# Three small stages of a mixing layer as plain float32 matmuls instead of split products

### What is the reference?

```python
xn = rmsnorm(x, g_mix)
z = xn @ w_in                      # b, c, h (384 each), u_f (256), u_p (384)
y_a = b_gate * conv(c_gate * h)
f = real(fft2(u_f, over tokens and the 64 channels of a head, ortho))
y_b = f @ w_f                      # per head, 64x64
y_c = (window_mean(u_p) - u_p) @ w_p * scale    # per group, 96x96
x = x + concat(y_a, y_b, y_c) @ w_out
x = x + (silu(xn2 @ w1) * (xn2 @ w3)) @ w2      # xn2 = rmsnorm(x, g_ffn)
out = rmsnorm(x, g_final)
```

### What was edited?

The Fourier projection, the pool mixing and the spectrum mixing call `nc.tensor.matmul` once on float32 tiles, without split operands. The splits of the Fourier weights, the pool weights, the turned spectrum, the pooled values, the joined mixing matrix and the turned-back spectrum go, or become one plain copy out of PSUM (the turned spectrum by ScalarE and VectorE, the mixing matrix by ScalarE). The matmuls read the weights where the load put them. The second Fourier weight is loaded ahead of the `x_own` load, and the order of the loads behind it shifts; `g_ffn`, whose place the pool weights now use, is loaded when the pooling is done.

```diff
 NW = len(STREAM)
-SPLITS = [[i + 2] for i in range(NF)] + [[10, 11], [12, 13]]
-REST = range(14, NW)
+SPLITS = [[i + 2] for i in range(NF)] + [[10], [11]]
+REST = range(NZ + 3, NW)
+SPLIT = [n for n in range(NW) if STREAM[n][0] in ("z", "out")]
 RAW_A, RAW_B = 3, 4
...
-POOL_LO = [n for n in range(NW) if STREAM[n] in (("z", 0), ("z", 4), ("z", 6), ("z", 8), ("four", 0), ("out", 1),
+POOL_LO = [n for n in range(NW) if STREAM[n] in (("z", 0), ("z", 4), ("z", 6), ("z", 8), ("out", 1),
                                                 ("out", 2), ("out", 5))]
...
         sp.dma_start(tab[:, :, :, :], t["turn"].to_broadcast([P, 4, 2, P])).then_inc(tab_ld, 16)
-        for n in range(NF, REST[0] - 1):
+        for n in range(NF, NZ + 2):
             w_load(n)
...
         sp.wait_ge(abg, 2)
-        out0 = REST[1]
+        out0 = REST[0]
         w_load(out0)
-        w_load(REST[0] - 1)
         w_load(out0 + 1)
-        w_load(REST[0])
+        w_load(STREAM.index(("mix", 0)))
         for n in range(out0 + 2, NW - 2):
...
         w13_load(2)
-        sp.wait_ge(u_mm, 1)
+        sp.wait_ge(p_mm, CT)
         sp.dma_start(g_ffn[:, :], t["g_ffn"].to_broadcast([P, D])).then_inc(gffn_ld, 16)
...
         def w_split(n):
-            act.wait_ge(w_ld[RAW_SLOT[n]], 16 * (before_in_slot(n)[0] + 1))
+            act.wait_ge(*w_landed(n))
             kind, i = STREAM[n]
...
                 act.wait_ge(z_mm, i - 1)
-            elif kind == "four":
-                act.wait_ge(dft_mm, NF)
             elif kind == "out":
...
-        def at_split(side):
-            act.wait_ge(ab_tr, side + 1)
-            if side == 0:
-                act.wait_ge(dft_mm, NF)
-            nc.scalar.activation(at_hi[:, :, side, :], turned(2 * side), ACT.Copy).then_inc(ath, 1)
+        def at_tokens():
+            act.wait_ge(dft_mm, NF)
+            act.wait_ge(ab_tr, 1)
+            nc.scalar.activation(at[:, :, 0, :], turned(0), ACT.Copy).then_inc(at_tok, 1)
...
                 act.wait_ge(mix_mm, 1)
-                nc.scalar.activation(mix_hi[:, :, :, :], mix_ps, ACT.Copy).then_inc(mix_h, 1)
+                nc.scalar.activation(mix[:, :, :, :], mix_ps, ACT.Copy).then_inc(mix_set, 1)
             if Z[i + 1][0] != HZ:
                 z_out(i + 1)
-            if i >= NF:
-                at_split(i - NF)
-            for n in SPLITS[i][1:]:
-                w_split(n)
             if i == NF:
-                act.wait_ge(pr_done, 1)
-                nc.scalar.activation(pr_hi[:, :, :], pr[:, :, :], ACT.Copy).then_inc(prh, 1)
+                at_tokens()
         z_out(STEPS)
-        for n in REST[:4]:
+        for n in REST[:3]:
             w_split(n)
...
             nc.scalar.activation(ys_hi[:, 5 + o, :], yp_ps(o), ACT.Copy, scale=pscale[:, o:o + 1]).then_inc(ysp_h, 1)
-        w_split(REST[4])
-        act.wait_ge(ab_done, 2)
-        nc.scalar.activation(ab_hi[:, :, :, :], ab[:, :, :, :], ACT.Copy).then_inc(abh, 1)
-        for n in REST[5:8]:
+        for n in REST[3:7]:
             w_split(n)
...
-        def at_split(side):
-            dve.wait_ge(ath, side + 1)
-            split_lo(at_lo[:, :, side, :], turned(2 * side), at_hi[:, :, side, :]).then_inc(atl, 1)
+        def at_mirrors():
+            dve.wait_ge(dft_mm, NF)
+            dve.wait_ge(ab_tr, 2)
+            nc.vector.tensor_copy(at[:, :, 1, :], turned(2)).then_inc(at_mir, 1)
...
                 z_out(i + 1)
-            if i == 0:
-                dve.wait_ge(mix_h, 1)
-                split_lo(mix_lo[:, :, :, :], mix_ps, mix_hi[:, :, :, :]).then_inc(mix_l, 1)
             if not u_first:
                 z_out(i + 1)
-            if i >= NF:
-                at_split(i - NF)
-            for n in SPLITS[i][1:]:
-                w_split(n)
             if i == NF:
-                dve.wait_ge(prh, 1)
-                split_lo(pr_lo[:, :, :], pr[:, :, :], pr_hi[:, :, :]).then_inc(prl, 1)
-        w_split(REST[0])
+                at_mirrors()
         z_out(NZ - 1)
         conv_lo(CT - 1)
-        w_split(REST[1])
+        w_split(REST[0])
         turn_back()
...
                                            ).then_inc(ysp_l, 1)
-        dve.wait_ge(abh, 1)
-        split_lo(ab_lo[:, :, :, :], ab[:, :, :, :], ab_hi[:, :, :, :]).then_inc(abl, 1)
-        for n in REST[2:-1]:
+        for n in REST[1:-1]:
             if n not in POOL_LO:
...
-        for c in range(FC):
-            pe.wait_ge(*w_done(STREAM.index(("four", c))))
-        pe.wait_ge(atl, 2)
+        four = [STREAM.index(("four", c)) for c in range(FC)]
+        for n in four:
+            pe.wait_ge(*w_landed(n))
+        pe.wait_ge(at_tok, 1)
+        pe.wait_ge(at_mir, 1)
         for c in range(FC):
             for k in range(KT):
-                ins = product(ps[:, 0, c * 2 * P:(c + 1) * 2 * P], (wf_hi[c][:, k, :], wf_lo[c][:, k, :]),
-                              (at_hi[:, k, :, :].rearrange("p a t -> p (a t)"),
-                               at_lo[:, k, :, :].rearrange("p a t -> p (a t)")), k == 0, k == KT - 1)
+                ins = nc.tensor.matmul(ps[:, 0, c * 2 * P:(c + 1) * 2 * P], w_blocks(four[c])[:, k, :],
+                                       at[:, k, :, :].rearrange("p a t -> p (a t)"), start=(k == 0), stop=(k == KT - 1))
         ins.then_inc(u_mm, 1)
-        pe.wait_ge(prl, 1)
-        pe.wait_ge(*w_done(STREAM.index(("mix", 0))))
+        pe.wait_ge(pr_done, 1)
+        pooling = STREAM.index(("mix", 0))
+        pe.wait_ge(*w_landed(pooling))
         for o in range(CT):
...
             for n in blocks:
-                i = POOL_BLOCKS[n][0]
-                ins = product(yp_ps(o), (wp_hi[:, n, :], wp_lo[:, n, :]), (pr_hi[:, i, :], pr_lo[:, i, :]),
-                              n == blocks[0], n == blocks[-1])
+                ins = nc.tensor.matmul(yp_ps(o), w_blocks(pooling)[:, n, :], pr[:, POOL_BLOCKS[n][0], :],
+                                       start=(n == blocks[0]), stop=(n == blocks[-1]))
             ins.then_inc(p_mm, 1)
...
             out_part(n, conv, True, False)
-        pe.wait_ge(abl, 1)
+        pe.wait_ge(ab_done, 2)
         for c in range(FC):
             for q in range(2):
-                ins = product(yf_ps[:, c, :], (mix_hi[:, c, q, :], mix_lo[:, c, q, :]),
-                              (ab_hi[:, c, q, :], ab_lo[:, c, q, :]), q == 0, q == 1)
+                ins = nc.tensor.matmul(yf_ps[:, c, :], mix[:, c, q, :], ab[:, c, q, :], start=(q == 0), stop=(q == 1))
         ins.then_inc(yf_mm, 1)
...
         for i in range(CT, 2 * CT):
```

More of the change, by code:

```diff
@@ L138, in program @@
     (ident, wconv, pscale, half_eps, ss_e, rs_e, ss_f, rs_f, ss_n, rs_n, ss_o, rs_o, invcnt, tab,
-     mix_hi, mix_lo, wp_hi, wp_lo, junk) = place(
+     mix, junk) = place(
         nc, AT_SMALL, ("ident", [P, P]), ("wconv", [P, CT, 3]), ("pscale", [P, CT]), ("half_eps", [P, 4]),
@@ L142, in program @@
         ("rs_n", [P, 2]), ("ss_o", [P, 2, 2]), ("rs_o", [P, 2]),
-        ("invcnt", [P, CT, EXT]), ("tab", [P, 4, 2, P]), *pair("mix", [P, FC, 2, P]),
-        *pair("wp", [P, len(POOL_BLOCKS), P]), ("junk", [P, 2, D], BF16))
+        ("invcnt", [P, CT, EXT]), ("tab", [P, 4, 2, P]), ("mix", [P, FC, 2, P]),
+        ("junk", [P, 2, D], BF16))
     minus_half, eps = half_eps[:, 0:2], half_eps[:, 2:4]
@@ L152, in program @@
                            for n, at in enumerate((7, 6, 5, 4, 3, 2, 1, 0))])
-    wf_hi, wf_lo = zip(*[place(nc, AT_FOLD + 8 * K * (1 + n), *pair(f"wfour{n}", [P, KT, P])) for n in range(FC)])
     trig_hi, trig_lo = place(nc, AT_TRIG, *pair("trig", [P, NF, 2, P]))
     trig_raw, dft, wf = place(nc, AT_Z, ("trig_raw", [P, NF, 2, P]), ("dft", [P, 2, P]), ("wf", [P, FC, P]))
-    at_hi, at_lo = place(nc, AT_TRIG, *pair("at", [P, KT, 2, P]))
+    (at,) = place(nc, AT_TRIG, ("at", [P, KT, 2, P]))
     x_ext, g_b = place(nc, AT_EXT, ("x_ext", [P, ET, D]), ("g_b", [P, D]))
@@ L160, in program @@
     xT_hi, xT_lo = place(nc, AT_XT, *pair("xT", [P, KT, EXT]))
-    fa, fb, ab, ab_hi, ab_lo = place(nc, AT_XT, ("fa", [P, FC, 2, P]), ("fb", [P, FC, 2, P]),
-                                     ("ab", [P, FC, 2, OWN]), *pair("ab", [P, FC, 2, OWN]))
+    fa, fb, ab = place(nc, AT_XT, ("fa", [P, FC, 2, P]), ("fb", [P, FC, 2, P]),
+                                     ("ab", [P, FC, 2, OWN]))
     w_raw_a, w_hi, w_lo = place(nc, AT_W, ("w_raw_a", [P, RAW_A, D]), *pair("w", [P, 2, KT, P]))
     (w_raw_b,) = place(nc, AT_EXT, ("w_raw_b", [P, RAW_B, D]))
-    pr, pr_hi, pr_lo, c_sb, u, X, yc = place(
-        nc, AT_Z, ("pr", [P, CT, OWN]), *pair("pr", [P, CT, OWN]), ("c_sb", [P, CW]), ("u", [P, CW]),
+    (pr,) = place(nc, AT_Z, ("pr", [P, CT, OWN]))
+    c_sb, u, X, yc = place(
+        nc, AT_Z + 9 * K, ("c_sb", [P, CW]), ("u", [P, CW]),
         ("X", [P, BW]), ("yc", [P, 2, OWN]))
@@ L195, in program @@
         m.sem(f"fold_{n}") for n in ("ms", "rs", "scaled", "sum", "hi", "lo", "mm"))
```

(19 more changed lines are left out.)

### What does the profiler show before the change?

The page is one execution under the profiler, slowest core; times in us unless marked ns, Lnnn a source line. Parts: engine busy times, 40 slices in busy tenths (PEclk is TensorE's granted clock), DMA queues, the critical chain, the costliest instruction groups (busy, mean ns, idle before and its releaser), DMA issues.

```text
span 357.5 us, 4239 instructions; the slowest of 8 cores (345.7 to 357.5 us)
## 1 busy us (share of the span) xinstructions
PE 317.4 (89%) x1657; PEld 278.6 (78%) x1657; DVE 235.5 (66%) x243; ACT 177.8 (50%) x258; POOL 89.5 (25%) x73
## 2 busy tenths in 40 slices
PE   0468966996997799999999999999999999999991
PEld 0367855995997788799888888888888888888881
DVE  0458988999982996636665556656666656665335
ACT  2566875671453536216664445555444454544323
POOL 1537699879961520210000000000000000000002
PEclk9998998687788868888888889999999999999997
DMA  7999744821168098383444444444555555520003
GB/s 170 315 347 293 234 163 176 266 84 64 47 221 255 2 308 338 142 274 115 176 177 178 176 176 178 177 179 180 184 196 212 198 204 202 200 72 0 2 0 117
DMA packets 13892, 62.55 MB, mean 175 GB/s; under 512 B 1792, under 2 KB 2176, under 8 KB 10032
## 3 DMA queue, kind: packets, MB, share of 16 engines
q1 hardware_dynamic: 13872, 62.28, 49.8%
HBM read 61.22 MB, written 1.05 MB: 174 GB/s over the span
## 4 chain that ended last, share of the span: by engine, by line
PE 60%; DVE 16%; DMA 8%; POOL 7%; ACT 4%; issue 3%; SPq 0%; DVEq 0%; POOLq 0%; ACTq 0%
PE ps L970 25%; PE ps L972 12%; PE ps L273 7%; PE ps L274 7%; PE ps L275 7%; DVE fold_lo L269 4%; DVE fold_e L711 3%; DMA w_raw_a<-in_wp 3%; DMA x_ext<-in_x_ext 3%; DMA g_ffn<-in_g_ffn 2%; ACT junk L506 2%; DVE wo_lo L269 2%; POOL xfold L418 2%; DVE xfold L711 1%; POOL rs_f L405 1%
## 5 line engine op out<-in xcount | busy, mean ns | idle before, releaser
L970 PE MATMUL ps<-xf,w_hi 128*128 128x512 f32 (+1 forms) x384 | 134.1, 400 | 0.0
L269 DVE TENSOR_TENSOR w_lo<-w_raw,w_hi 128x2048 fp32r<-128x2048 f32 (+1 forms) x44 | 77.4, 1758 | 44.3 <-ACT w_hi L596 32.7
L972 PE MATMUL ps<-xf,w_lo 128*128 128x256 f32 (+1 forms) x384 | 106.5, 277 | 0.0
L970 PEld LDWEIGHTS ps<-xf,w_hi 128*128 128x128 f32 x384 | 76.4, 199 | 14.6
L972 PEld LDWEIGHTS ps<-xf,w_lo 128*128 128x128 f32 x384 | 77.0, 201 | 0.9
L410 POOL TENSOR_TENSOR ss_o<-ss_o 128x1 f32<-128x1 f32 x2 | 0.8, 380 | 194.2 <-ACT junk L506 194.2
L672 ACT ACTIVATE g<-ps 128x256 f32<-128x256 f32 x44 | 16.5, 377 | 55.4 <-PE ps L972 55.4
L588 ACT ACTIVATE w_hi<-w_raw 128x2048 fp32r<-128x2048 f32 x22 | 41.8, 1902 | 1.1 <-DMA w_raw<-in_w 1.1
L273 PE MATMUL ps<-w_hi,h_hi 128*128 128x512 f32 x88 | 35.4, 402 | 0.0
L274 PE MATMUL ps<-w_lo,h_hi 128*128 128x512 f32 x88 | 35.3, 401 | 0.0
L275 PE MATMUL ps<-w_hi,h_lo 128*128 128x512 f32 x88 | 35.1, 399 | 0.0
(11 more groups left out here) (123 smaller groups left out, 540.7 us busy)
## 6 DMA issues: line engine op xcount, KB each, us to landing
w_raw<-in_w SPq DMA_DIRECT2D x22, 1024.0 KB, 5.7
w_raw<-in_w SPq DMA_DIRECT2D x22, 512.0 KB, 3.3
xfold<-in_x_fold SPq DMA_DIRECT2D x8, 1024.0 KB, 10.4
w_raw_a<-in_wz SPq DMA_DIRECT2D x12, 512.0 KB, 8.6
w_raw_b<-in_wo SPq DMA_DIRECT2D x8, 512.0 KB, 7.0
x_ext<-in_x_ext SPq DMA_DIRECT2D x2, 512.0 KB, 6.3
w_raw_a<-in_wfour SPq DMA_DIRECT2D x2, 512.0 KB, 5.9
xm<-in_x_own SPq DMA_DIRECT2D x1, 1024.0 KB, 7.4
```

The costliest lines, as they stand in the source:

```text
L269: return nc.vector.tensor_tensor(out, whole, hi.bitcast(F32), ALU.subtract)
L970: nc.tensor.matmul(out.rearrange("p n q t -> p (n q t)"), w13_hi[f % 3][:, w, k, :], xf[:, k, n, :, :].rearrange("p n q t -> p (n q t)"), ...
L972: ins = nc.tensor.matmul(out[:, :, 0, :], w13_lo[f % 3][:, w, k, :], xf[:, k, n, 0, :], start=False, stop=(k == KT - 1))
```

### How fast was the old version?

| | before |
|---|---|
| time, median of 3 runs (lowest to highest) | 363.82 us (363.66 to 364.41) |
| span of the profiled execution, slowest core (core 1) | 357.5 us |
| spans of the eight cores | 345.7 to 357.5 us |
| granted TensorE clock, core 1; cores 5 and 6 | 0.895; 0.967 and 0.974 |
| TensorE busy | 317.4 us (89%) |
| VectorE, ScalarE, GpSimd busy | 235.5, 177.8, 89.5 us |
| share of TensorE in the chain that ended last | 60% |
| TensorE busy between 109 and 150 us, core 1 | 36.45 of 41 us |
| the same, cores 5 and 6 | 32.41 and 31.89 of 41 us |
| granted clock there, core 1; cores 5 and 6 for most of it | 0.81; 1.00 |

### What was expected?

TensorE's own work and its waits were taken to bound the kernel in turn around the change. Terms of +3.1 (passes), -4.4 (stops), -1.2 (transfers) and -0.3 (VectorE split) gave -2.8 us: 361.0 us, 80% between 358.6 and 363.4.

### Did it help?

Change in run time: +0.48%.

| | before | after |
|---|---|---|
| time, median of 19 runs each (lowest to highest) | 364.12 us (363.04 to 365.40) | 365.72 us (364.13 to 370.61) |
| ratio after to before | | 1.0048, 95% interval 1.0029 to 1.0067 |
| span of the profiled execution, slowest core | 357.5 us (core 1) | 363.9 us (core 1) |
| TensorE busy, core 1 | 317.4 us | 321.9 us |
| VectorE, ScalarE, GpSimd busy, core 1 | 235.5, 177.8, 89.5 us | 225.8, 173.7, 87.4 us |

The change makes the kernel slower by 1.6 us. The ratio is taken over the executions in the faster of two states alone, so it is not quite the quotient of the medians. The two profiled spans differ by 6.4 us, which is not the change's size: in the execution profiled before, six cores ran at nearly full clock, and in the one after all eight were held down for a long stretch.

The account below looks back on a forecast made before the run.

Parts of the forecast that it names:

- the transfers gain as well: Behind the stops, output-weight loads and g_ffn come about 4 us sooner, no new wait following; -1.2 us in the sum.
- The added passes: Plain float32 products in Fourier projection, pooling and spectrum mixing add 0.1 us each; 27 products, 2.7 to 3.5 us in all.
- The price of a product: A plain float32 product of 256 columns takes about 0.4 us at full clock, nearer 0.5 at core 1's 0.81.
- The two stops: TensorE's core 1 waits for split Fourier weights (2.31 us) and an output weight's low half (2.08 us) go: 4.4 us won.
- The strongest way to the other side: Core 1 is TensorE-bound at 0.81 clock, stops only move to output-weight loads, added passes stay: 365.5 us; slower given 0.07.
- keep its length: The feed-forward part, bounded by TensorE, keeps its length; the whole -2.8 us falls before it.

### Why was the prediction wrong?

**The forecast.** 361.0 us was forecast for a kernel of 363.8 us, 2.8 us faster; it takes 365.72 against 364.12 us, slower by 0.48% (0.29 to 0.67%). The main cause is a load that the change moved. The 1 MB load of x_own, which only a late residual needs, now stands in the queue behind the second Fourier weight, whose buffer comes free only at about 101 us; on core 1 its issue moved from 95.00 to 101.57 us. It then shares 102 to 120 us with the pool weights and the output weights. With that one load moved back the changed kernel has the lower median of the two on two chips, 361.50 against 363.66 us and 360.97 against 362.94, and the change as it is took 365.41 us on the second. With the order alone put into the kernel before, it goes from 362.94 to 365.71 us. The spread of single executions leaves these medians unsure by several us; the cores, compared at the same clock, show the effect more firmly.

**How large it is.** On cores that keep nearly full clock the order costs 1.2 us in the changed kernel (mean span 347.2 against 346.0 us) and 1.7 in the one before (350.1 against 348.4). The feed-forward part, which follows all the stages that were changed, starts at 152.1 us in the mean of eight cores before, at 151.1 with the change, and at 149.7 with the load moved back. So the change without the move gains 2.4 us there, close to the 2.8 of the forecast, and the move takes back 1.4. Cores at full clock accordingly finish 1.2 us sooner with the change than before (347.2 against 348.4 us). In most executions some pairs of cores are held at a granted clock of 0.81 for about 160 us. On these the move costs 5.8 us in the changed kernel (363.7 against 357.9 us; 4.2 us without the cores with a mean clock under 0.88), more than at full clock, and the slowest held core sets the time. That the whole is slower than the kernel before, and not faster by the 1 us that it gains ahead of the feed-forward part, comes from the held cores. How the load order acts on them is open. Nor is it known how many pairs were held in the 19 executions of the kernel before, against 3.8 of 4 in those of the change, so a part of the 1.6 us may belong to the clock alone.

**The step that failed.** It was the one that said the transfers gain as well: that the output-weight loads and g_ffn would come about 4 us sooner, "so that no new wait follows", with 1.2 us for it in the sum. That looked at when buffers come free and not at what the queue puts ahead of them, though the changed loop bound stood in the diff. On core 1 the four output-weight loads took 18.83 us to issue (18.89 before), g_ffn went out 1.7 us sooner, the residual's wait for it grew from 1.24 to 1.70 us, and a new wait of 1.59 us for the pool weights appeared. Behind that wait TensorE's clock fell to 0.50 of full speed for about 3 us. With x_own early the loads took 13.78 us and g_ffn went out at 129.89 us against 134.88 before, so the transfers come as forecast once the queue is in order. The 1.2 us does not: the residual comes sooner too, and waited 2.12 us.

**The added passes.** They were priced at 2.7 to 3.5 us. The price of a product was right: one of 256 columns is recorded as two instructions, and the 32 of the Fourier projection take 6.7 us from first to last start on a core at full clock and 8.1 us on a held one, about 0.43 and 0.52 us a product. A pass of a split product with 256 columns starts every 0.133 us at 0.81 of the clock, so the plain product is worth about four. The Trainium skill ("FP8 and Floating Point Precision", TensorE Precision Notes) gives true float32 four passes, and the trace agrees, with 0.52 against 0.133 us. What is not shown is that the passes are all on the path. With a fourth pass added to the products of the kernel before, cores at full clock keep their span (348.7 against 348.8 us), held ones lose 0.6 us, and the feed-forward part starts no later (152.0 against 152.1 us): the passes run in the wait for the output weights. The median of that kernel rose by 2.3 us, and how much of it the passes cause is open.

**The two stops.** That TensorE's stops of 2.31 and 2.08 us on core 1 would go was half right. The projection starts 4.3 us sooner on core 1, but the lead is eaten in the wait for the pool weights, in the slow clock behind it and in a wait of 0.90 us ahead of the output projection, where 0.6 us is left. On the cores at full clock in a second trace of the change the second stop is 0.50 to 3.48 us long. With the load moved back it is gone on the held cores and 0.53 us at most on the others. With 7 of the 16 projection products left out of the changed kernel, the wait for the pool weights grew to 3.88 us on one core and the kernel did not get faster (367.68 us). So in this stretch the transfers bound the changed kernel, not TensorE.

**The strongest way to the other side.** The prediction named "the stops only move to the output-weight loads, and the added passes stay: 365.5 us". The stops did move to loads, and the time is within 0.3 us. That it is so close is luck: the cause it gave, TensorE's columns, is not the main one.

**The feed-forward part.** It was said to keep its length. It does on cores at full clock: 183.1 us before and after. On held cores it lasts 191 to 200 us, by when the clock falls and comes back, and the time is read from those. The trace of before was taken in an execution with one held pair; all eight cores of the trace of after were held. The forecast took no account of it, though the two clocks stood in the profile before.

### What carries over to other kernels?

When a change reorders an in-order load queue, list each load with what it waits for and what stands behind it: one that waits for a late buffer delays all behind it, also those that nobody needs soon but that then fill the stretch in which others are needed. A stage that waits for its weights to land gains nothing from a faster engine; look at the landing times first. And measure a change of the arithmetic apart from the change of the load order that comes with it: here, on cores at full clock, they were worth -2.4 and +1.2 us. Where the clock of some cores changes from one execution to the next, compare cores at the same clock, and the start of a stage that follows all that was changed, before comparing whole times.

### What did the runs show of the hardware?

- On a chip with all eight cores at work, pairs of cores are held at a granted clock of 0.81 of full speed, between TensorE's two levels, 1.2 and 2.4 GHz. A 512-column pass then starts every 0.26 us. The Trainium skill ("TensorE: Matmul & The Clock Gate", Seeing it yourself) has this level as a peak-current limit, 13/16 or 1.95 GHz, that takes a whole die while the load lasts. The level agrees. The extent does not: in one execution cores 0 and 1 had a mean clock of 0.90 and cores 2 and 3 of the same die 0.97, and the clock went back to 1.00 with TensorE still fully busy, at about 215 us on the pair held earliest and at about 291 us on the latest.
- When a pair falls matters as much as whether. Four cores, with the stretch at 0.81 (broken only by short falls to 0.50) and the length of the feed-forward part: from about 57 to 215 us, 190.5 us (core 1 before); 99 to 259 us, 195.9 us (core 6 of the change); 113 to 273 us, 197.5 us (its core 1); 127 to 291 us, 199.7 us (core 4 of the change with fewer products). The stretch is about 160 us long on each, so a late one has more of the feed-forward part in it. What starts it is open.
- A stop of TensorE can cost more than its length. On core 1 of the change a stop of 1.59 us was followed by about 3 us at 0.50 of full speed, and on core 1 of the kernel before one of 2.08 us by a fall of the same length. With x_own loaded early, core 1 did not stop from 93 to 150 us and its clock stayed at 0.81.
- More pairs were held where x_own was loaded late in the changed kernel (1.9 against 1.1 of 4 on one chip; on the other 3.5 with fewer products against 2.1), but not in the kernel before (1.4 against 1.5). Whether the load order has a part in it is open.
